# Dense layers of four mixed blocks: each rounded product of 512 tokens issued as two of 256

**Trace summary.** One profiled execution on the slowest core, in us unless ns is written; L12 is line 12 of the kernel. 1 busy time (PEld: TensorE's weight loads), 2 busy tenths in 40 slices (PEclk: granted clock), 3 DMA queues, 4 the chain that ended last, 5 costly groups with the idle time before them and its releaser, 6 DMA issues. The chain is left out here.

```text
span 4489.7 us, 55531 instructions
## 1 busy us (share of the span) xinstructions
PE 3978.8 (89%) x21440; PEld 3323.9 (74%) x21440; DVE 1620.2 (36%) x2849; ACT 1316.8 (29%) x2310; POOL 194.7 (4%) x160
## 2 busy tenths in 40 slices
PE   7998888998898888899797888998978879999998
PEld 5777775776677777677565776786755679999997
DVE  2365535233246443523326543333254421111112
ACT  2364533231246452323123323221223311111111
POOL 0150100000023100000000000000000000000000
PEclk9997888998998778899897989998976789999999
DMA  3100012221200001222120012222210025454443
GB/s 120 42 1 1 0 38 76 93 94 53 85 24 1 1 0 38 85 84 103 47 84 15 1 38 88 86 96 74 84 67 0 19 96 190 159 181 185 154 163 126
DMA packets 51465, 324.69 MB, mean 72 GB/s; under 512 B 6528, under 2 KB 7424, under 8 KB 20352
## 3 DMA queue, kind: packets, MB, share of 16 engines
q1 hardware_dynamic: 51328, 322.85, 20.2%
HBM read 319.68 MB, written 2.10 MB: 72 GB/s over the span
## 5 line engine op out<-in xcount | busy, mean ns | idle before, releaser
L491 PE MATMUL bank<-high 128*128 128x512 f32 x2480 | 980.8, 395 | 116.1 <-DVE low L585 81.2
L492 PE MATMUL bank<-low,high 128*128 128x512 f32 x2480 | 976.3, 394 | 0.0
L493 PE MATMUL bank<-high,low 128*128 128x512 f32 x2480 | 975.5, 393 | 0.0
L491 PEld LDWEIGHTS bank<-high 128*128 128x128 f32 x2480 | 473.0, 191 | 224.0 <-issue 67.3
L492 PEld LDWEIGHTS bank<-low,high 128*128 128x128 f32 x2480 | 473.6, 191 | 98.6
L493 PEld LDWEIGHTS bank<-high,low 128*128 128x128 f32 x2480 | 472.5, 191 | 99.9
L549 DVE TENSOR_TENSOR low<-weight_ring,high 128x2048 fp32r<-128x2048 f32 (+1 forms) x144 | 319.2, 2218 | 553.2 <-ACT high L506 553.2
L2952 PE MATMUL bank<-chosen,glu_ring 128*128 128x176 f32 x2816 | 422.0, 313 | 0.0
L2952 PEld LDWEIGHTS bank<-chosen,glu_ring 128*128 128x128 f32 x2816 | 420.1, 190 | 0.0
L506 ACT ACTIVATE high<-weight_ring 128x2048 fp32r<-128x2048 f32 (+1 forms) x144 | 266.6, 1852 | 268.9 <-PE bank L493 230.1
L2963 PE MATMUL bank<-hidden,down_ring 128*128 128x176 f32 x1408 | 211.3, 313 | 0.0
(11 more groups left out here) (489 smaller groups left out, 4847.1 us busy)
## 6 DMA issues: line engine op xcount, KB each, us to landing
glu_ring<-in_w_expert SPq DMA_DIRECT2D x88, 1024.0 KB, 4.9
weight_ring<-in_w_ff SPq DMA_DIRECT2D x64, 1024.0 KB, 4.8
down_ring<-in_w_expert_down SPq DMA_DIRECT2D x64, 704.0 KB, 5.0
weight_ring<-in_w_in SPq DMA_DIRECT2D x22, 1024.0 KB, 4.8
weight_ring<-in_w_ffe SPq DMA_DIRECT2D x22, 1024.0 KB, 4.8
weight_ring<-in_w_downe SPq DMA_DIRECT2D x16, 704.0 KB, 4.0
weight_ring<-in_w_ino SPq DMA_DIRECT2D x11, 1024.0 KB, 4.8
weight_ring<-in_w_ine SPq DMA_DIRECT2D x9, 1024.0 KB, 4.9
```

Of the source, the lines that this page charges most:

```text
L491: nc.tensor.matmul(mem.bank[b][:, :], whole, high[:, k, :], start=(k == 0), stop=False)
L492: nc.tensor.matmul(mem.bank[b][:, :], whole, low[:, k, :], start=False, stop=False)
L493: last = nc.tensor.matmul(mem.bank[b][:, :], rest, high[:, k, :], start=False, stop=(k == kt - 1))
```

**Timings so far.**

| what | value |
|---|---|
| time, median of 2 | 4493.34 us (4492.37 to 4494.3) |
| the profiled execution's own time | 4491.53 us |
| its span in the profile | 4489.7 us |
| PE busy | 3978.8 us (89%), 21440 multiplies |
| PE weight loads busy | 3323.9 us (74%), 21440 loads |
| VectorE busy | 1620.2 us (36%) |
| ScalarE busy | 1316.8 us (29%) |
| mean granted clock of TensorE | 0.901 |

**Reference program.**

```python
for l in range(DEPTH):                                   # first block, D_FF = 4096
    u = rms_norm(x, pre_mix_w[l]) @ w_in[l]
    ...
    y = jnp.concatenate([y_conv, y_diff, y_delta], axis=-1) @ w_out[l]
    x = x + rms_norm(y, post_mix_w[l])
    h = rms_norm(x, pre_mlp_w[l])
    y = jnp.square(jax.nn.relu(h @ w_ff1[l])) @ w_ff2[l]
    x = x + rms_norm(y, post_mlp_w[l])
...
p = hn @ e_w_in[i]                                       # second block, even layer, FFN_DIM = 2816
h = h + jnp.concatenate([ya, yb], axis=-1) @ e_w_out[i]
h = h + (jax.nn.silu(hn @ w_gate) * (hn @ w_up)) @ w_down
...
p = hn @ o_w_in[i]                                       # odd layer: then o_w_out and the experts
```

**Modification.** Each of the three products of a block of 128 inputs is issued as two multiplies of 256 tokens, into columns 0 to 255 and 256 to 511 of the same bank. The weights are the same for both halves; the two of a pair follow each other. Only the first multiply into a bank carries `start`, and only the last carries `stop`. Rounding, evacuation, waits and signals are as before.

```diff
+            token_halves = [slice(h * SEQ // 2, (h + 1) * SEQ // 2) for h in range(2)]
...
                         whole, rest = w_high[:, s, at:at + P], w_low[:, s, at:at + P]
-                        nc.tensor.matmul(mem.bank[b][:, :], whole, high[:, k, :], start=(k == 0), stop=False)
-                        nc.tensor.matmul(mem.bank[b][:, :], whole, low[:, k, :], start=False, stop=False)
-                        last = nc.tensor.matmul(mem.bank[b][:, :], rest, high[:, k, :], start=False, stop=(k == kt - 1))
+                        for n, c in enumerate(token_halves):
+                            nc.tensor.matmul(mem.bank[b][:, c], whole, high[:, k, c], start=(k == 0 and n == 0),
+                                             stop=False)
+                        for c in token_halves:
+                            nc.tensor.matmul(mem.bank[b][:, c], whole, low[:, k, c], start=False, stop=False)
+                        for n, c in enumerate(token_halves):
+                            last = nc.tensor.matmul(mem.bank[b][:, c], rest, high[:, k, c], start=False,
+                                                    stop=(k == kt - 1 and n == 1))
                     last.then_inc(product[b], 1)
```

**Effect.** New time over old: 1.0276, so slower.

| | before | after |
|---|---|---|
| time, first comparison | 4493.34 us (2 runs) | 4625.3 us (4623.8 to 4626.79, 2 runs) |
| span of the profiled execution | 4489.7 us | 4625.0 us |
| time, repeated beside the experiments | 4511.27 us (4491.51 to 4517.81, 9 runs) | 4616.38 us (4604.44 to 4620.96, 5 runs) |

The kernel after is slower: ratio 1.0276, 95% interval 1.0237 to 1.0314. The repetition gave 1.0235, 1.0209 to 1.026.

What follows compares the result with a forecast made beforehand. The prediction took TensorE to set the pace in the dense layers, with the added weight loads on its path. Low clock allowed for, 95 us plus 2 us for longer code gave 4493 + 97 = 4590 us, range 4490 to 4720 us.

Steps and rivals of the forecast that it cites:

- The main cause: Dense layers: 7440 products become pairs of 256-column multiplies, each pair 240 ns, adding 7440 x 13.4 = 100 us at full clock.
- the 13.4 ns: Dense layers, full clock: time per multiply beyond streaming 512 columns (226.7 against 213.3 ns), taken as a price per multiply and load.
- the rival that expected no change: Dense layers: the 13.4 ns belongs to columns, with loads fully overlapped, so the time stays at 4493 us.
- The low clock pays nothing: Dense layers: about one multiply in twenty runs at 1.2 GHz without the extra price, leaving 95 us of the 100.
- The load as the limit: Dense layers: weight loads set the pace at 134 ns per multiply, 268 ns a pair, 305 us more, 4800 us.
- 2 us outside the dense layers: Starts of stages: longer code there adds perhaps 2 us.

**Why the prediction was right, and where a step was off.**

The kernel slowed from 4493.3 to 4625.3 us, by 132 us, and the forecast was 4590 us, 97 us more, in a range of 4490 to 4720. When both kernels were run again side by side, the difference was 105.1 us.

**The main cause, as forecast.** Each of the 7440 float32r products in the dense layers pays for one weight load more. At the full clock a multiply with its load took 226.7 ns for 512 columns and 120.0 ns for 256, which is one column per 2.4 GHz cycle (213.3 and 106.7 ns) plus the same 13.4 ns; two short ones take 240 ns. 7440 x 13.3 ns are 99 us, and the dense layers, from their first multiply to the next stage's, grew by 102.7 us, from 1788.2 to 1890.9. The low clock closes most of the difference: products begun at it went from 153 to the equal of 183 (366 of 14880 multiplies), each at 427 ns, and with that the starts add up to 102 us. A second profile of the same kernel gave 1890.9 us again. The forecast had read the 13.4 ns from the distance between starts and not from the mean duration (395 ns, 287 after), and had named 120 ns.

**What the 13.4 ns belongs to.** The forecast said: to the multiply with its load, not to columns streamed. The measured 120.0 ns confirm that against the rival that expected no change. One run says more: with 64 instead of 128 weight columns loaded in a third of the multiplies, six multiplies took 707 ns instead of 720, 6.5 ns less per half load. So it is not a fixed price of one more instruction: it goes with the columns loaded, or with the output rows written, which were halved too; no run separates these. Nor does every load cost it. In the kernel before, the plain float32 products of other stages have the same load of 128 columns, and at the full clock their starts lie 149 ns apart for 176 columns (experts) and 429 ns for 512 (norms). The difference of 336 columns makes 0.83 ns a column, two cycles, and only 2.3 ns are left on top. Why a float32r multiply pays more at 2.4 GHz, and nothing at 1.2, stays open.

**The low clock pays nothing: right, but its share was too large.** At 1.2 GHz a half took 213 ns, two of them the 427 ns of one whole product. The forecast gave one multiply in twenty to it; by the records of the kernel before it is one in fifty (153 of 7440), which alone makes the forecast some 3 us too low.

**The load as the limit: not at 256 columns, but close.** The forecast priced this rival at 268 ns a pair, 4800 us, from the other stages' products of 128 columns (at most 134 ns), and left that time outside its own range. The pair took 240 ns. The 134 ns was busy time over their number, with slow clock and tails in it. At the full clock these products start 112 ns apart, and the trace of the kernel before shows a load's own time, in multiplies of 2 columns that each have a load of 128 (granted clock 1.00; what counts is from the start of the first row to that of the last):

```profile
1430.01 2.76 PEld L1212 LDWEIGHTS bank<-const_cols,squares 128*128 128x128 f32 x24
1430.12 2.74 PE L1212 MATMUL bank<-const_cols,squares 128*128 128x2 f32 x24
...
1432.69 0.64 PEld L1202 LDWEIGHTS bank<-const_cols,g 128*128 128x128 f32 x5
```

Twenty-four loads take 2.68 us, 112 ns each, with next to nothing streamed. So the limit could be read beforehand, and it lies under the 120 ns of a half. It exists for float32r as well: with each product cut into 384 and 128 columns two loads followed each other in 108 to 110 ns, a pair took 287 ns, and the kernel 4942.7 us. With each product cut into four multiplies of 128 columns a start came every 213 ns, 256 cycles at 1.2 GHz. So a load of 128 columns needs some 256 cycles or a little more, and 256 streamed columns cover it; no run lies between 128 and 256 columns. The Trainium skill, "TensorE: Matmul & The Clock Gate", section "LDWEIGHTS (loading the stationary operand)", gives the time of a load in ns as its columns divided by 1.2. For 128 columns that is an estimate of 106.7 ns; the 108 to 112 ns agree at the full clock, and at the low clock the 213 ns measured here decide. The Trainium skill says on the same page, in its part on packing small matmuls ("The mechanism"), that a load overlaps with running multiplies only when the row groups differ, though it also has loads into a background weight buffer pulled ahead of them. Here the traces decide against the first: loads and multiplies of all 128 rows start 120 ns apart, where one after the other (108 and 106.7 ns) would take some 215.

**The term that came out larger: 2 us outside the dense layers.** The forecast put them there for longer code at the starts of stages. In the first comparison it was 32.7 us, in stages whose code is the same, and not as waiting: span less busy time of TensorE is 510.9 us before and 508.0 after. Mixer stretches that took 450.6 and 273.2 us took 461.3 and 288.8, with VectorE and ScalarE as busy as before and the granted clock down from 0.83 and 0.84 to 0.80 and 0.78. Repeated on one chip, the kernel before took 4491.5 to 4517.8 us and the kernel after 4604.4 to 4621.0; the difference of the medians is 105.1 us, so that only 2.4 us are left for all but the dense layers. That this is near the forecast's 2 us is luck, since single runs of one kernel lie up to 26 us apart. Of the 27 us by which the first comparison was larger, 18 are the kernel before, faster then (4493.3 against 4511.3), and 9 the kernel after. The first mixer was back at 450.8 us. So most of the 30 us above the dense layers' growth is how the clock happened to be granted in those few runs. In the one profile with the dense layers made 95.2 us longer by whole multiplies these mixers kept their clock, too. One mixer remains open: it took 286 to 289 us in five profiles with all products cut and 267 to 273 us in the three others; the repeated comparison leaves room for up to some 15 us there.

**What to carry to other kernels.**

A cut of a float32r product along its moving columns repeats the weight load, and the load is not free at the full clock: count 13.4 ns for every multiply with a load of 128 columns, from the distance between starts; with plain float32 it was 2.3 ns. Keep the streamed columns at 256 or more for a load of 128, each of them and not only on average: 384 and 128 cost 47 ns more than 256 and 256, and what lies between 128 and 256 was not run. Look in the trace at hand for multiplies of few columns before such a cut is priced: the distance of their starts at the full clock is the load's own time. Here it was 112 ns, where the busy time of other products had suggested up to 134. And compare stage by stage before a total is explained, since the granted clock moved unchanged stages by 10 to 20 us.

**What the runs showed of the hardware beyond this.**

- With 128 columns per multiply the granted clock was 0.50, 1.2 GHz, in all eleven dense stretches, while the profile showed multiplies and loads in flight without a gap. The same 128-column load then took 213 ns, and the kernel doubled to 9138 us. Busy time of TensorE did not tell that.
- A multiply's recorded start can lie ahead of the end of its load: with 384 and 128 columns the multiply of 384 was recorded as started 56 ns after its load began, while loads took 108 ns. The lost time shows as a long distance to the next start, 228 ns instead of the 173 that 384 columns and 13.4 ns make. Whether the multiply waits at its start or while it runs is not shown.
- With only the middle one of three products cut, the extra multiply with its load cost 16.5 ns, not 13.4; this was not explained.
- A multiply of 2 columns with a load of 128 takes as long as the load, 112 ns at the full clock and 213 at the low one.
